# One-column products strewn among the products of an output tile, and a new order of the first four half tiles

### What does this kernel compute?

```python
a_lat = modulate(h_lat, g_norm_mix[i], sh1, sc1)     # rms_norm * (1 + scale) + shift

def fourier_mix(a, w_out):
    B, L, D = a.shape
    ag = a.reshape(B, L, FNET_GROUPS, FNET_GROUP_DIM).astype(jnp.float32)
    f = jnp.fft.fft2(ag, axes=(1, 3), norm="ortho").real
    return f.astype(a.dtype).reshape(B, L, D) @ w_out

h_lat = h_lat + gt1 * y_lat
h_lat = h_lat + gt2 * conv_ffn(modulate(h_lat, g_norm_ffn[i], sh2, sc2), ...)
```

### What was edited?

The one-column products of feature tile `b` now follow the product of block `b` of the second half of output tile 0, one after the other for all eight blocks. The column is collected in bank 5 in place of bank 3, with a wait until ScalarE has copied what the bank held. Then comes the second half of tile 1, then the wait for column 0, the first half of tile 0 and the first half of tile 1. The passes over data are the same in number.

```diff
-        dc_psum = ps[:, 3, 0:KT]
+        dc_psum = ps[:, 5, 0:KT]
...
+            pe.wait_ge(f_q_copied, KT - 1)
             pe.wait_ge(f_made, 3 * (KT - 2))
             pe.wait_ge(dc_step, DC_SUMMED)
-            for m in range(KT):
+
+            def dc_column_of(m):
+
                 g, e = m // 2, m % 2
                 for k in range(2):
                     c0 = k * 2 * GROUP + e * P
                     ins = mm(dc_psum[:, m:m + 1], raw[:, 2, c0:c0 + P], udc[:, 2 * g + k:2 * g + k + 1], start=k == 0, stop=k == 1)
-            ins.then_inc(dc_step, 1)
+                return ins
...
                 pe.wait_ge(fnet_split, m + 1)
                 if n == 0:
                     t_ = halves[1]
-                    tile(ps[:, FNET_BANKS[n], t_], None, fnet_weights(m), act_hi[:, :, t_], act_lo[:, :, t_], (f_ready, 0))
+                    for b in range(KT):
+                        pe.wait_ge(f_ready, b + 1)
+                        product(ps[:, FNET_BANKS[n], t_], *w_block(fnet_weights(m), b), act_hi[:, b, t_], act_lo[:, b, t_],
+                                b == 0, b == KT - 1)
+                        ins = dc_column_of(b)
+                    ins.then_inc(dc_step, 1)
+                    continue
+                if n == 1:
+                    tile(ps[:, FNET_BANKS[n], halves[1]], None, fnet_weights(m), act_hi[:, :, halves[1]], act_lo[:, :, halves[1]])
                     pe.wait_ge(dc_step, DC_READY)
                     t_ = halves[0]
+                    tile(ps[:, FNET_BANKS[0], t_], None, fnet_weights(0), act_hi[:, :, t_], act_lo[:, :, t_]).then_inc(fnet_done, 1)
                 tile(ps[:, FNET_BANKS[n], t_], None, fnet_weights(m), act_hi[:, :, t_], act_lo[:, :, t_]).then_inc(fnet_done, 1)
```

### What did one profiled run look like?

How to read it: one execution, slowest core, us unless ns; L and a number is a source line. 1 busy time by engine, 2 the same in 40 slices (tenths; PEclk the granted TensorE clock), 3 DMA queues, 4 the chain that set the end, 5 groups by cost and what they waited for, 6 DMA issues and landing times.

```text
span 1520.8 us, 26991 instructions
## 1 busy us (share of the span) xinstructions
PE 1500.8 (99%) x9405; PEld 1359.0 (89%) x9405; DVE 1045.7 (69%) x1605; ACT 634.3 (42%) x1142; POOL 1012.5 (67%) x802
## 2 busy tenths in 40 slices
PE   8999999999999999999999999999999999999997
PEld 7898999998887899999888888888888999999897
DVE  7877777873428477766943667676457787777954
ACT  6443566650113355565122213232235555554442
POOL 4735877766666777776764647566466787776684
PEclk9999999999999999999999999999999999999999
DMA  9942333344233334445342232322232333332332
GB/s 376 404 151 72 103 104 97 103 151 160 97 111 87 94 112 118 119 126 152 95 124 69 84 109 83 119 73 83 70 97 84 97 111 103 103 110 86 94 114 69
DMA packets 236237, 179.24 MB, mean 118 GB/s; under 512 B 5376, under 2 KB 214528, under 8 KB 235776
## 3 DMA queue, kind: packets, MB, share of 16 engines
q1 hardware_dynamic: 234864, 171.91, 36.4%
q10 hardware_dynamic: 1296, 6.29, 1.2%
HBM read 172.94 MB, written 5.24 MB: 117 GB/s over the span
## 4 chain that ended last, share of the span: by engine, by line
PE 57%; DVE 5%; issue 2%; POOL 2%; ACT 1%; DMA 1%; POOLq 0%; DVEq 0%; ACTq 0%
PE ps L1077 19%; PE ps L1080 19%; PE ps L1081 19%; DMA raw<-in_w_ff_up 1%; POOL tmp L931 1%; POOL w_lo L949 0%; POOL tmp L940 0%; DVE wide_lo L3132 0%; DVE ps L3118 0%; DVE act_lo L3126 0%; DVE ps L3119 0%; DVE ps L3120 0%; DVE tmp L3117 0%; PE ps L1512 0%; DVE gates_r L3126 0%
## 5 line engine op out<-in xcount | busy, mean ns | idle before, releaser
L1077 PE MATMUL ps<-act_hi,w_hi 128*128 128x256 f32 (+1 forms) x864 | 284.0, 329 | 2.9 <-ACT gates L1898 1.3
L917 POOL TENSOR_TENSOR w_lo<-raw,w_hi 128x1024 fp32r<-128x1024 f32 x110 | 274.6, 2497 | 9.2
L1080 PE MATMUL ps<-act_hi,w_lo 128*128 128x256 f32 (+1 forms) x864 | 280.4, 325 | 0.0
L1081 PE MATMUL ps<-act_lo,w_hi 128*128 128x256 f32 (+1 forms) x864 | 280.3, 324 | 0.0
L1077 PE MATMUL ps<-wide_hi,w_hi 128*128 128x512 f32 (+2 forms) x733 | 261.1, 356 | 1.5 <-POOL w_lo L917 0.6
L1080 PE MATMUL ps<-wide_hi,w_lo 128*128 128x512 f32 (+2 forms) x733 | 260.4, 355 | 0.0
L1081 PE MATMUL ps<-wide_lo,w_hi 128*128 128x512 f32 (+2 forms) x733 | 260.4, 355 | 0.0
L914 POOL TENSOR_TENSOR w_hi<-raw,zero 128x1 fp32r<-128x1 f32 x110 | 30.1, 273 | 261.3 <-PE ps L1077 260.4
L949 POOL TENSOR_TENSOR w_lo<-raw,w_hi 128x512 fp32r<-128x512 f32 x128 | 165.5, 1303 | 52.5 <-ACT w_hi L1646 51.9
L1077 PEld LDWEIGHTS ps<-act_hi,w_hi 128*128 128x128 f32 x864 | 165.5, 192 | 19.6 <-issue 3.2
L1080 PEld LDWEIGHTS ps<-act_hi,w_lo 128*128 128x128 f32 x864 | 165.6, 192 | 13.9 <-issue 1.4
(11 more groups left out here) (325 smaller groups left out, 3956.4 us busy)
## 6 DMA issues: line engine op xcount, KB each, us to landing
raw<-in_w_in SPq DMA_DIRECT2D x88, 512.0 KB, 4.1
gates<-in_w_mod_t SPq DMA_DIRECT2D x20, 1024.0 KB, 10.4
raw<-in_w_ffn_up SPq DMA_DIRECT2D x40, 512.0 KB, 3.8
raw<-in_w_ffn_down SPq DMA_DIRECT2D x22, 512.0 KB, 3.5
raw<-in_w_ff_gate SPq DMA_DIRECT2D x22, 512.0 KB, 3.8
raw<-in_w_ff_up SPq DMA_DIRECT2D x22, 512.0 KB, 3.8
raw<-in_w_r_out SPq DMA_DIRECT2D x16, 512.0 KB, 3.4
raw<-in_w_ff_down SPq DMA_DIRECT2D x16, 512.0 KB, 3.8
```

The source lines that it names most:

```text
L917: nc.gpsimd.tensor_tensor(w_lo[:, two, :], raw[:, slot, :], f32(w_hi[:, two, :]), SUB).then_inc(split_done, 1)
L1077: ins = mm(o, w, a, start=start, stop=False)
L1080: mm(o, wl, a, start=False, stop=False)
L1081: return mm(o, w, al, start=False, stop=stop)
```

### How fast was the old version?

| | before |
|---|---|
| time, median of 3 | 1522.35 us (1522.3 to 1522.35) |
| the profiled execution's own time | 1522.58 us |
| its span in the profile | 1520.8 us |
| TensorE (PE) busy | 1500.8 us, 99% |
| VectorE (DVE) busy | 1045.7 us, 69% |
| GpSimd (POOL) busy | 1012.5 us, 67% |
| ScalarE (ACT) busy | 634.3 us, 42% |
| mean granted TensorE clock | 0.996 of full speed |
| moved by DMA | 179.24 MB, mean 118 GB/s |

### What was expected?

The prediction took TensorE, paced by its clock, as the bound: 9.4 us in place of 12.4, up to 3 us less, about 1.06 kept at the first sums; 1522.35 - 1.0, about 1521.4 us, range 1519.7 to 1523.0.

### Faster or slower?

The kernel needs nearly the same time, 0.14% more.

The change makes the kernel slower: 1524.62 us as a median of 22 runs (1523.95 to 1526.51), against 1522.46 us of the kernel before (1522.30 to 1523.27), 2.16 us more; the ratio is 1.0014, with a 95% interval from 1.0008 to 1.0021. The profiled execution took 1524.65 us, with a span of 1522.9 us (before 1520.8).

What follows compares the result with a forecast made beforehand.

Steps and rivals of the forecast that it cites:

- TensorE's part: From 47.54 us to the end of tile 0: clock holds among strewn columns; 9.4 us in place of 12.4, up to 3 less.
- The rival that it named: Strewn columns too thin, clock stays at half through the second tile's half: 1.5 us more, 1523.9 us; no separate chance given.
- The failing step: At the first token half's sums of squares (93.56 us): only about 1.06 of 3 us kept, and the microsecond lasts behind them.
- The push: The fourth panel's load, waiting for the strewn columns, might delay the chain feeding the first sums; no size given.
- the 1.06 us: Gain kept at the first sums of squares: they start at 93.56, their last input is done at 92.50.
- Behind it TensorE is the bound: After the first sums of squares TensorE sets the pace, so the microsecond lasts to the end: 1522.35 - 1.0 us.

### Why was the prediction wrong?

The forecast was 1521.4 us, within 1519.7 to 1523.0; measured were 1524.62. The kernel stayed within 0.2% of the one before, to which the prediction gave 0.92, but on the other side than forecast. The main cause is a weight load that the change holds back by 2 us (issued at 54.07 in place of 52.11): with one other load issued ahead of it, the kernel took 1522.75 us, as long as the kernel before.

**TensorE's part was right.** It said that the clock would hold among the strewn columns and that TensorE would gain up to 3 us. The granted clock stayed at 1.00 from 47.5 to 60 us (0.73 on average before), and the last pass ahead of the first sums of squares started at 90.85 in place of 93.44, 2.6 us earlier. The rival that it named, the clock falling among the columns, did not happen. But this part lay off the path that sets the end.

**The failing step** was the sentence that of 3 us about 1.06 are kept at the first sums of squares, less if the held load of the fourth panel pushes their input, and the one behind it, that from there on TensorE is the bound and the microsecond lasts. Both failed: the first sums started 0.49 us later than before (94.05 after 93.56) and not 1.06 us earlier, and behind them TensorE was not the bound: where it came to the next sums ahead of the kernel before, with the held load released, it waited there 0.85 us for ScalarE.

The push was named as a possible deduction but left at nothing in the sum, and it is the main cause of the slowdown: it measured 1.41 us at the first sums (their last square starts at 93.49 in place of 92.08), more than the 1.06 us that the sum had as its gain. The strewn columns end about 2 us later than the block of columns did (ScalarE takes the column at 54.03 in place of 52.07). SyncE issues loads in order, so the held load of the fourth panel holds all others; DMA fell from about 400 to 86 GB/s between 54 and 55 us, and the first panels of the next stage came 1.46 us late (ScalarE started on them at 79.39 and 83.23, before at 77.93 and 81.77). With one load of 1 MB issued ahead of that wait and nothing else altered, the kernel took 1522.75 us, ratio 1.0000 to the kernel before, and that square started at 91.76: the loss was gone. With VectorE's idle time behind the column taken away instead, it stayed at 1524.68 us.

"Behind it TensorE is the bound" overlooked a second meeting point 12 us later. The sums of squares of the second token half started at 106.09 in the kernel before. TensorE's own last pass ahead of them started at 105.82; ScalarE's last square ended at 105.54 + 0.40 = 105.94. Both came together, so an earlier TensorE could gain next to nothing. From ScalarE's and TensorE's timelines, before, then after:

```profile
105.54 0.40 ACT L1987 ACTIVATE tmp<-res 128x256 f32<-128x256 f32 x1
105.82 0.28 PE L1081 MATMUL ps<-act_lo,wide_hi 128*128 128x256 f32 x1
106.09 0.67 PE L1172 MATMUL ps<-tmp,ones 128*128 128x256 f32 x2
```
```profile
106.96 0.40 ACT L1999 ACTIVATE tmp<-res 128x256 f32<-128x256 f32 x1
107.97 0.28 PE L1081 MATMUL ps<-act_lo,wide_hi 128*128 128x256 f32 x1
108.09 0.59 PE L1175 MATMUL ps<-tmp,ones 128*128 128x256 f32 x2
```

The square comes out of a chain that TensorE does not drive: last square of the first half, table load, root, VectorE's reciprocal, and then the normalisation in VectorE's and ScalarE's order, with the residuals of the second half in between. Pushed by 1.4 us, that chain alone makes its last square end at 107.36 (106.96 + 0.40); in the profiled execution TensorE, slowed by the half clock after its wait, came a little later still, at 108.09. That is 2.00 us behind 106.09, and the first tile of 512 columns after it starts 1.93 us late (126.22, before 124.29): the measured 2.16 us to within two tenths.

How much of it is the half clock? In that one execution at most 108.09 - 107.36, 0.7 us. With the wait filled by passes that nobody reads, so that the clock stayed at 1.00, the median was only 0.26 us lower, 1524.36; and with VectorE's part of the column moved, TensorE idled for 3.1 us, the clock stayed at 1.00, and the time was still 1524.68 us. In those two executions the square of the first half started at 93.99 and 94.16, 1.9 and 2.1 us later than before, so the chain alone makes up the loss there. The mean granted clocks of the 22 runs of the changed kernel agree: the six at 0.997 or 0.998 took 1523.95 to 1524.48 us (median 1524.1), the 15 at 0.996, the traced one among them, 1524.37 to 1525.35 (median 1524.7), and the one at 0.995 took 1526.51. That puts the half clock at some 0.6 us, as far as these means tell (they cover the whole span, with its other low stretches), and even the six are 1.6 us above the kernel before. So the half clock is a share of the loss in some executions; the late chain is in all that were traced.

That the chain is the limit was shown from its own side. With ScalarE's table load moved out of it (1.28 us of its time), and the load ahead of the wait, the kernel took 1521.61 us, 1.14 us less than without the moved table load, and all 11 runs were below the lowest of the kernel before timed beside it (1522.44). The kernel before with the table load moved alone came to 1521.70 us, 1.11 below the same kernel without it, with seven of 11 runs below that lowest one. So what is worth a microsecond here is the chain; the strewn columns are not needed for it in the median. They may steady it: with them all 11 runs were at or below 1522.32 us, without them four of 11 were at 1522.82 us or more, one sample each.

The profile had warned of neither by its shares. TensorE shows as busy for 99% of the span. The Trainium skill, "Perfetto Trace Analysis", section "Identifying the Most-Contended Engine", says that the busy share of matrix products is not a good measure of how close one is to the roofline, and gives pipelining as its reason. This case agrees by another reason: TensorE at half clock counted as busy all the same (2.10 of 2.10 us busy from 51.90 to 54.00 at a clock of 0.50). And 2.6 us less of TensorE's busy time before the sums gave nothing.

### What carries over to other kernels?

Ahead of a change that makes the busiest engine faster in one stage, follow its lead to every later point where it meets another engine, not only to the next, and read the slack at each: here the first had 1.06 us and the second 0.15 in the one execution traced. When an engine's signal moves later, list who waits for it in order: a load queue held for 2 us by one semaphore made the panels 25 us later arrive 1.5 us late, and issuing one independent load ahead of the wait undid that.

### What did the runs show of the hardware?

- The same instructions on the same data brought low clocks (0.50) of quite different length: about 6.8 us (50.1 to 56.9) in one execution of the block of columns, about 3.4 us (51.1 to 54.6) in another. A stretch of low clock read from one trace is one sample.
- The clock after a wait is not the same each time either: after 2.9 us of waiting TensorE went on at 0.50 (94.25 to 97.5) in one execution, after 3.1 us at 1.00 in another, with the same instructions on TensorE.
- The table switch of the square root cost ScalarE 1.28 us and nothing more: with the load moved away, the root started 0.03 us after the square's end (93.65 after 93.22 + 0.40), with it 1.31 us after (95.06 after 93.35 + 0.40). The Trainium skill, "ScalarE activation tables: per-element evaluation and per-set limits", section "What a function is on this engine", puts two functions in different sets one table load of 1283 ns apart, and the rows agree.
